# A two-layer hybrid trunk: elementwise products moved between engines, a recursion's last level on quarter blocks, waits filled and reordered

## What was changed

- GpSimd's products in SBUF go to other engines: the broadcast of `a` to ScalarE; `xdt`, `xdd`, `dxs`, the cosine product of the rotation, r*k and the difference with `v_first` to VectorE. The factor `r_k` goes into the 8-column operand `hsel`.
- The first level's mask of the recursion is made by VectorE (`LT0`); levels 1 to 4 stay on GpSimd; level 5 has none.
- The last level works on 64x64 blocks: the lower left quarter's products alone, and the result is copied instead of added.
- Residues are placed between a sum of squares and the wait for GpSimd's root of it; others are moved by one place.
- VectorE's wait for the whole table of constants stands just ahead of the segments of the SSD, no more at the start of the layer.
- In the merge, the first branch opens its four banks in two pairs, and the residue of quarter 23 comes after `ml`.

```diff
+        hsel = sm(8)
...
                     for c in range(CT):
-                        m = mm(b[:, 8 * tt + 2 * c:8 * tt + 2 * c + 2], w_rk[:, c, tt * P:(tt + 1) * P], cst("headsel"),
+                        m = mm(b[:, 8 * tt + 2 * c:8 * tt + 2 * c + 2], w_rk[:, c, tt * P:(tt + 1) * P], hsel[:, 2 * c:2 * c + 2],
                                start=True, stop=True)
...
                 for v in range(LEVELS):
                     for g in range(2):
 
-                        need(pe, "LTm", l, 12 * tt + 2 * v + g + 1)
+                        if v == 0:
+                            need(pe, "LT0", l, 2 * tt + g + 1)
+                        elif v < LEVELS - 1:
+                            need(pe, "LTm", l, 8 * tt + 2 * (v - 1) + g + 1)
                         if v == 0:
                             need(pe, "Xi", l, 2 * tt + g + 1)
                         else:
                             need(pe, "Xu", l, 10 * tt + 2 * (v - 1) + g + 1)
                         b = open_bank(pe, "A", ("P1", l, tt, v, g), "P1", l, 12 * tt + 2 * v + g + 1)
                         for i in range(4):
-                            m = mm(b[:, i * P:(i + 1) * P], w_LT[:, 4 * g + i, :], w_X[:, 4 * g + i, :],
-                                   start=True, stop=True)
+                            if v < LEVELS - 1:
+                                m = mm(b[:, i * P:(i + 1) * P], w_LT[:, 4 * g + i, :], w_X[:, 4 * g + i, :],
+                                       start=True, stop=True)
+                            else:
+
+                                m = mm(b[0:64, i * 64:(i + 1) * 64], w_AT[0:64, 4 * g + i, 0, 64:P],
+                                       w_X[0:64, 4 * g + i, 0:64], start=True, stop=True)
                         full(m, ("P1", l, tt, v, g))
...
                         for i in range(4):
-                            xt, p1 = w_XT[:, 4 * g + i, :], w_P1[:, 4 * g + i, :]
-                            lhs, rhs = (xt, p1) if v < LEVELS - 1 else (p1, xt)
-                            m = mm(b[:, i * P:(i + 1) * P], lhs, rhs, start=True, stop=True)
+                            if v < LEVELS - 1:
+                                m = mm(b[:, i * P:(i + 1) * P], w_XT[:, 4 * g + i, :], w_P1[:, 4 * g + i, :],
+                                       start=True, stop=True)
+                            else:
+                                m = mm(b[0:64, i * 64:(i + 1) * 64], w_P1[64:P, 4 * g + i, 0:64],
+                                       w_XT[64:P, 4 * g + i, 64:P], start=True, stop=True)
                         full(m, name)
...
                         i = key[1]
                         need(pe, "yl", l, i + 1)
                         names = [("br", l, i, half, tt) for half in range(2) for tt in range(TT)]
-                        bs = [open_bank(pe, "A", name, "brprod", l, 4 * i + j + 1) for j, name in enumerate(names)]
+                        bs = [None] * 4
+                        for j in range(4) if i else ():
+                            bs[j] = open_bank(pe, "A", names[j], "brprod", l, 4 * i + j + 1)
                         late = (2, 3) if i == 2 else ()
-                        for q in range(4):
+                        if i == 0:
+                            for js in ((0, 1), (2, 3)):
+                                for j in js:
+                                    bs[j] = open_bank(pe, "A", names[j], "brprod", l, j + 1)
+                                for q in (0, 1):
+                                    for j in js:
+                                        last_one = branch_product(bs[j], n0 + q, q, j)
+                                    if js[0]:
+                                        up(last_one, "q_used")
+                        for q in range(2 if i == 0 else 0, 4):
                             if q not in late:
                                 for j, b in enumerate(bs):
                                     last_one = branch_product(b, n0 + q, q, j)
...
                     b = bank(act, ("xbc", l, j))
                     up(copy(s_raw[:, 2 * j:2 * j + 2, 3:3 + T], b[:, :].rearrange("p (c t) -> p c t", c=2)), "xbc_raw")
                     highs(l, 6 + 2 * j)
+                    if j == 0:
+                        need(act, "dt_done", l, 2)
+                        for tt in range(TT):
+                            up(copy(s_ab[:, 8 * tt:8 * tt + 8, :], over(a_tok[:, 8 * tt:8 * tt + 8], P)), "a_bcast")
                     if j < 3:
                         highs(l, 7 + 2 * j)
...
                     for v in range(LEVELS):
                         for g in range(2):
                             b = bank(act, ("P1", l, tt, v, g))
-                            up(copy(w_P1[:, 4 * g:4 * g + 4, :], b[:, :].rearrange("p (h n) -> p h n", h=4)), "P1")
+                            if v < LEVELS - 1:
+                                up(copy(w_P1[:, 4 * g:4 * g + 4, :], b[:, :].rearrange("p (h n) -> p h n", h=4)), "P1")
+                            else:
+                                up(copy(w_P1[64:P, 4 * g:4 * g + 4, 0:64],
+                                        b[0:64, 0:256].rearrange("p (h n) -> p h n", h=4)), "P1")
                             if v:
                                 b = bank(act, ("XTC", l, tt, v - 1, g))
                                 up(copy(w_XT[:, 4 * g:4 * g + 4, :], b[:, :].rearrange("p (h n) -> p h n", h=4)), "XTc")
...
+                dve.wait_ge(sem("const"), 16)
                 for tt in range(TT):
                     segment(2 * tt)
                     segment(2 * tt + 1)
                     lows(l, 14 + 2 * tt)
                     masked(tt)
+                    if tt:
+                        for t2 in range(TT):
+                            need(dve, "xs_tok", l, t2 + 1)
+                            up(TTo(h8(s_xdt[:, t2, :]), h8(s_xs[:, t2, :]), over(dt_tok[:, 8 * t2:8 * t2 + 8], DH),
+                                   ALU.mult), "xdt")
+                        need(dve, "cs_exp", l, 1)
+                        own(dve, "xdt")
+                        up(TTo(h8(s_xdd), h8(s_xdt[:, 0, :]), over(ecs[:, 8:16], DH), ALU.mult), "xdd")
                     weights(2 * tt)
                     lows(l, 15 + 2 * tt)
                     weights(2 * tt + 1)
+                for tt in range(TT):
+                    up(TTo(h8(s_dx[:, tt, :]), h8(s_xs[:, tt, :]), over(row("dskip"), DH), ALU.mult), "dxs")
                 need(dve, "zsig", l, 2)
                 lows(l, 20)
...
                         own(dve, "yo_used")
-                    need(dve, "dxs", l, tt + 1)
+                    own(dve, "dxs")
                     up(TTo(y, s_dx[:, tt, :], bank(dve, ("yd", l, tt))[:, :], ALU.add), "yd_used")
...
                     up(V.tensor_reduce(g2[:, 0:2], s_sq.rearrange("p (g n) -> p g n", g=2), AX.X, ALU.add), "ssm_ss")
+                    lows(l, 21 + 2 * tt)
                     need(dve, "ssm_rstd", l, tt + 1)
                     up(TTo(y.rearrange("p (g n) -> p g n", g=2), y.rearrange("p (g n) -> p g n", g=2),
                            over(g2r[:, 0:2], 256), ALU.mult), "yssm")
...
                 for j in range(4):
+                    need(dve, "qraw", l, j + 1)
+                    s = slice(2 * j, 2 * j + 2)
+                    up(TTo(r_qk[:, s, :], r_raw[:, s, :], rep(cst("cos"), 2), ALU.mult), "qcos")
                     b = bank(dve, ("rot", l, j))
                     up(TTo(r_t, b[:, :].rearrange("p (c t) -> p c t", c=2), rep(cst("sin"), 2), ALU.mult), "rot_used")
                     own(dve, "rot_used")
-                    need(dve, "qcos", l, j + 1)
+                    own(dve, "qcos")
                     up(TTo(r_qk[:, 2 * j:2 * j + 2, :], r_qk[:, 2 * j:2 * j + 2, :], r_t, ALU.add), "qkT")
                     own(dve, "qkT")
                     if j % 2:
...
                     up(V.tensor_reduce(r8[:, 0:8], r_sq.rearrange("p (h n) -> p h n", h=8), AX.X, ALU.add), "ret_ss")
+                    lows(l, 35 if tt == 0 else 38)
                     need(dve, "ret_rstd", l, tt + 1)
                     step(TTo(yh, yh, over(r8r[:, 0:8], DH), ALU.mult))
                     up(TTo(y, y, r_g[:, tt, :], ALU.mult), "yret")
...
-                lows(l, 44)
+                lows(l, 43)
+                for c in range(CT):
+                    up(TS(hsel[:, 2 * c:2 * c + 2], cst("headsel"), col(l, "rk", c), None, ALU.mult), "dve_step")
                 need(dve, "kkr", l, 1)
                 step(TTo(c1024(kk), c1024(kk), c1024(sq), ALU.mult))
                 step(TTo(c1024(w_b), c1024(kk), c1024(w_a), ALU.mult))
@@ -1991,10 +2040,11 @@
                 ct = lambda ap: ap.rearrange("p c (t n) -> p (c t) n", t=TT)
                 up(STT(ar[:, :, 0, :], ct(kk), -1.0, e1[:, :, 0, :], ALU.mult, ALU.mult), "ar")
                 up(TTo(ar[:, :, 1, :], ct(w_xm[:, 0:4, :]), e1[:, :, 1, :], ALU.mult), "ar")
-                lows(l, 45)
+                lows(l, 44)
                 up(TTo(c1024(w_k), c1024(k), c1024(w_e2), ALU.mult), "kb")
```

(55 more changed lines are left out.)

## The computation

```python
for layer in range(DEPTH):                     # DEPTH = 2
    h = rms_norm(x, norm1_w[layer])
    p_rw, p_ssm, p_ret, gate_logits = ...      # h @ w_in[layer], by columns
    y_rw, v_first = rwkv7_mix(p_rw, ...)       # state = state*w_t + sa*b_t + v_t*k_t, over the tokens
    y_ssm = mamba2_mix(p_ssm, ...)             # xs*dt, A*dt, chunks of 128 tokens, + d_skip*xs
    y_ret = retention_mix(p_ret, positions)    # rotary(q), rotary(k): t*cos -/+ t'*sin
    merged = None
    for i, y_b in enumerate((y_rw, y_ssm, y_ret)):
        gate = sigmoid(gate_logits[..., i*1024:(i+1)*1024])
        term = gate * (y_b @ w_branch[layer, i])
        merged = term if merged is None else merged + term
    x = x + merged @ w_out[layer]
    h2 = rms_norm(x, norm2_w[layer])
    x = x + (swiglu(h2, ...) if layer % 2 == 0 else moe_swiglu(h2, ...))
# inside rwkv7_mix
    bonus = sum(r_h * k_h * r_k, -1) * v_h
    v = v + (v_first - v) * sigmoid(v0 + (v @ v_down) @ v_up)      # layer 1 only
```

## Baseline

| | |
|---|---|
| time, median of 3 runs | 2118.5 us (2117.22 to 2118.84) |
| profiled execution, own time | 2120.23 us |
| its span in the profile | 2118.0 us |
| busy: TensorE / VectorE / ScalarE / GpSimd | 2000.0 / 1612.4 / 1255.4 / 147.4 us |
| chain that ended last | TensorE 75%, VectorE 13%, issue 6%, ScalarE 4%, GpSimd 1%, DMA 1% |

### Its profile

How to read it: one execution, slowest core, us unless ns; L and a number is a source line. 1 busy time by engine, 2 the same in 40 slices (tenths; PEclk the granted TensorE clock), 3 DMA queues, 4 the chain that set the end, 5 groups by cost and what they waited for, 6 DMA issues and landing times.

```text
span 2118.0 us, 29594 instructions
## 1 busy us (share of the span) xinstructions
PE 2000.0 (94%) x10924; PEld 1720.6 (81%) x10924; DVE 1612.4 (76%) x1841; ACT 1255.4 (59%) x1484; POOL 147.4 (7%) x131
## 2 busy tenths in 40 slices
PE   7998999989989997999889999999999999999996
PEld 7897988789979886988668888788887888788785
DVE  5768546655547776456579999999998999899996
ACT  4544335344445443245358777787877778787784
POOL 0211330000000302330000000000000000000000
PEclk9999999999999998999979999999999999999998
DMA  7342115435453242016439999898998989899992
GB/s 250 135 160 80 41 41 217 169 132 198 149 178 120 100 160 80 1 41 238 144 142 374 324 369 362 323 372 326 367 354 325 371 326 369 310 363 361 342 378 105
DMA packets 212833, 486.89 MB, mean 230 GB/s; under 512 B 10528, under 2 KB 14752, under 8 KB 212544
## 3 DMA queue, kind: packets, MB, share of 16 engines
q1 hardware_dynamic: 207936, 481.37, 62.9%
q10 hardware_dynamic: 4736, 3.40, 0.6%
HBM read 483.69 MB, written 1.05 MB: 229 GB/s over the span
## 4 chain that ended last, share of the span: by engine, by line
PE 75%; DVE 13%; issue 6%; ACT 4%; POOL 1%; DMA 1%; DVEq 0%; SPq 0%; POOLq 0%; ACTq 0%
PE bank L1258 8%; PE bank L1260 8%; PE bank L1259 8%; PE bank L1251 4%; PE bank L1253 4%; PE bank L1252 4%; DVE split L2347 3%; PE bank L610 2%; PE bank L951 2%; PE bank L973 2%; PE bank L1140 2%; PE bank L1143 2%; PE bank L1142 2%; PE bank L611 2%; PE bank L612 2%
## 5 line engine op out<-in xcount | busy, mean ns | idle before, releaser
L2347 DVE TENSOR_TENSOR split<-slab,split 128x1024 fp32r<-128x1024 f32 x672 | 800.3, 1224 | 50.2 <-ACT split L1738 30.4
L1738 ACT CAST split<-slab 128x1024 fp32r<-128x1024 f32 x672 | 698.4, 1051 | 156.5 <-PE bank L1260 97.3
L1258 PE MATMUL bank<-split 128*128 128x512 f32 x896 | 357.9, 399 | 13.9 <-DVE split L2347 13.8
L1260 PE MATMUL bank<-split 128*128 128x512 f32 x896 | 351.9, 393 | 0.0
L1259 PE MATMUL bank<-split 128*128 128x512 f32 x896 | 350.9, 392 | 0.0
L2065 DVE TENSOR_TENSOR split<-slab,split 128x1024 fp32r<-128x1024 f32 x122 | 148.3, 1224 | 137.0 <-ACT split L1619 136.3
L1619 ACT CAST split<-slab 128x1024 fp32r<-128x1024 f32 x122 | 126.9, 1049 | 171.3 <-PE bank L1143 60.9
L1258 PEld LDWEIGHTS bank<-split 128*128 128x128 f32 x896 | 169.5, 189 | 51.6 <-DVE split L2347 17.5
L1436 ACT CAST slab_r<-slab 128x1024 fp32r<-128x1024 f32 x116 | 121.2, 1052 | 143.6 <-PE bank L599 99.9
L1260 PEld LDWEIGHTS bank<-split 128*128 128x128 f32 x896 | 169.3, 189 | 36.8
L1259 PEld LDWEIGHTS bank<-split 128*128 128x128 f32 x896 | 169.8, 189 | 33.5
(11 more groups left out here) (355 smaller groups left out, 3581.7 us busy)
## 6 DMA issues: line engine op xcount, KB each, us to landing
slab<-in_moe_wg SPq DMA_DIRECT2D x112, 1024.0 KB, 7.0
slab<-in_moe_wu SPq DMA_DIRECT2D x112, 1024.0 KB, 7.1
slab<-in_moe_wd SPq DMA_DIRECT2D x112, 1024.0 KB, 7.0
slab<-in_w_in SPq DMA_DIRECT2D x32, 2048.0 KB, 7.9
slab<-in_w_branch SPq DMA_DIRECT2D x6, 2048.0 KB, 8.1
slab<-in_ffn_wg SPq DMA_DIRECT2D x5, 2048.0 KB, 7.7
slab<-in_ffn_wu SPq DMA_DIRECT2D x5, 2048.0 KB, 7.7
slab<-in_ffn_wd SPq DMA_DIRECT2D x5, 2048.0 KB, 7.7
```

The lines of the kernel that those rows point to most:

```text
L1258: mm(out[:, :], e_xh[:, par, kt, :], hi[:, ws], start=kt == 0, stop=False)
L1260: m = mm(out[:, :], e_xh[:, par, kt, :], lo[:, ws], start=False, stop=kt == KT - 1)
L1738: up(copy(ring(i)[0], e_raw[h % RAW][:, (i % 2) * QUARTER:(i % 2 + 1) * QUARTER]), "m_hi")
L2347: up(TTo(lo, e_raw[h % RAW][:, (i % 2) * QUARTER:(i % 2 + 1) * QUARTER], plain(hi), ALU.subtract), "m_lo")
```

## Measured

Run time went down by 1.5%.

The kernel after takes 2085.1 us (median of 4 runs, 2082.5 to 2089.5), the one before 2118.7 us (4 runs, 2117.2 to 2118.9): a ratio of 0.9845, with a 95% interval of 0.9833 to 0.9857. The change takes off 33.6 us, twice the 15 us of the forecast and outside its range.

What follows compares the result with a forecast made beforehand. The prediction took nearly full TensorE in the two layers' mixers as the bound; start 4, last level 6 and regained TensorE time 5 us sum to 15 us off 2118.5, so 2103.5 us, range 2095 to 2113.

Steps and rivals of the forecast that it cites:

- VectorE's account: Mixers of both layers: some 9 us a layer of new VectorE work, about paid for by the slowing that mostly goes.
- the 9 us a layer of added VectorE work: Mixers: seven to nine operations of 0.69 us, two of 1.15 us and the four masks, some 9 us a layer.
- the end of the slowing: VectorE in the mixers: with GpSimd's products gone its slowing mostly goes, which about pays for the new work.
- two signs of the slowing: VectorE before: two like operations take 1464 and 693 ns; the residue means 1337 ns against 1.14 us for the shortest.
- the 1.14 us: Length of the shortest residue in the chain, set against the residues' mean of 1337 ns.
- The start: Load of the constants, until 21.6 us: moving the wait back lets the first residues run earlier, 4 us won.
- The last level: Recursion: 64x64 weights and half-width moving side take half the time for 16 products; 1.5 us a level, four give 6 us.
- The order: Mixers and merge: residues inside root waits, earlier XTi and reordered merge regain TensorE 2.5 us a layer, 5 us in all.
- the earlier masked matrix: Mixers: the earlier XTi, counted with the residues' places and the reordered merge in one term of 5 us.
- The strongest way to the other side: VectorE's additions delay residues, slowing not GpSimd's: 18 us of work, half exposed, outweigh the last level; 2124 us; slower 0.03.

## Review

### Why the prediction had the right sign and half the size

**The main cause.** The products and copies that GpSimd made in SBUF beside VectorE held VectorE up, and through its residues TensorE. With only these products moved off GpSimd the kernel takes 2100.9 us instead of 2116.9 (14.2 us less by the ratio), and TensorE's idle time goes from 118.0 to 101.1 us. With them put back into the kernel after, it takes 22.5 us more. With products of constants added on GpSimd that nobody waits for, it takes 27.3 us more, and a VectorE operation of 692 ns takes 1452 ns, while TensorE's waits for GpSimd stay at 4.9 us. In the trace before, a product of 1.2 us on VectorE beside one on GpSimd takes 3.43 us and ends 1.09 us after GpSimd's. The Trainium skill, page "SBUF — State Buffer", section "Who interferes with whom", says that a VectorE instruction with two SBUF inputs contends with a GpSimd instruction that reads SBUF, that the shared ports are an exclusive lock, and that one with at most one SBUF input, outside the two-port performance modes, does not contend. The traces agree: the addition of a PSUM bank to an SBUF tile ran in 688 ns before, also while GpSimd made a mask, and the addition of two SBUF operands in 1464 ns. The other large part is the order of the merge, at most some 12 us.

**VectorE's account was the step that failed.** The forecast said that the 9 us a layer of added VectorE work and the end of the slowing would about cancel, so its sum holds no term for the products that left GpSimd; they brought 14 to 16 us by themselves. The new work was 11.6 us a layer (23.3 us in the two; the items that the forecast lists add up to 9.9 to 11.3 us, not 9). Even so VectorE's busy time fell by 15.6 us, which leaves some 37 us of slowing that ended. The residues alone fell from 153.9 us to 139.0 us for 116 of them (1352 to 1220 ns each), the two 3.43 us products to 1.22 us each, and the eight additions of the unit matrix from 1464 and 1272 ns in the two layers to 692 ns. The forecast had seen two signs of the slowing, the 1464 ns operation and the mean of the residues, but never added it up. Nor did it compare like with like for the residues: the 1.14 us that it set against their mean is a piece of the chain, which leaves out the overlap of back-to-back operations, and the undisturbed length is 1.22 us.

**The clock was left out of the sum.** The forecast summed idle time and work. The granted clock rose from 0.971 to 0.978 between the two profiles, by the estimate above 15.6 us of a span of 2.1 ms, and about 12 us by the median of all executions of the kernel after. In the last stretch of the mixers of layer 0 TensorE had the same 106 records and no idle time to speak of, and took 18.33 us at full clock instead of 23.19 us at 0.78; in the stretch ahead of it it had idled for 4.5 us in 34.6 before, 3.3 us in 34.0 after. It also went the other way: one stretch earlier, 26.67 us at 0.87 after the change against 23.45 us at 1.00. The Trainium skill, page "TensorE: Matmul & The Clock Gate", section "What's actually happening", says that the clock has two states, half and full, set by how busy the engine has been recently. Over whole spans the traces agree in direction (118.0 us idle at 0.971, 98.0 at 0.978), but not one for one: with the last level full the idle time was 98.4 us and the clock 0.973. What makes the clock fall at one place and not at another was not tested.

**The start: 4 us forecast, about 3 us by itself and nothing beside the moved products.** The wait for the constants was on the chain, and VectorE idled 5.7 us on it. With the wait moved, the first residue starts at 17.70 us instead of 21.59, but TensorE's first projection starts at 21.11 us instead of 21.10, and the first one with all three products at 26.27 instead of 26.41. TensorE was busy all that time with the products for `dt`, 6.87 us up to 21 us. What the earlier residues give shows only behind that. TensorE's first product with the broadcast of `a` starts at 50.53 us before. It starts at 47.55 us with the constants' wait moved and the products on GpSimd, at 46.92 and 47.30 us in two kernels with the products moved and the wait at its old place, and between 46.20 and 47.08 us in three kernels with both. Each change alone cures the same 3 us, a part of it idle time and a part clock (0.94 from 22 us on before, 1.00 after), so together they give them once.

**The last level: 6 us forecast, 3.4 us in the trace.** The forecast took the small products for half as long as the full ones; eight of them (sixteen records) take 1.44 us instead of 2.06, and the level 3.76 instead of 4.61 us. With the level full again the kernel takes 6.8 us more (5.3 by the ratios), and the rest of that is clock. That this is near the forecast of 6 us is luck.

**The order: 5 us forecast together with the earlier masked matrix.** The residues inside the waits for the roots give nothing that can be measured: without them the kernel takes 2085.2 us, with them 2085.1. The merge is worth more than the whole term: with its order put back too, 2098.5 us. TensorE's waits there for ScalarE's eviction (2.9 us) and for the residues of the merged rows (4.8 to 2.6 us) are 5.1 us. The rest is mostly clock, and why the merge's order should move the clock by that much isn't settled: between 235 and 315 us, ahead of the merge, the profile with the old order has a clock of 0.87 and the one with the new order 0.94, where both kernels run the same code. Part of the 12 us may thus be the clock's own spread.

**The strongest way to the other side,** that added VectorE work would outweigh everything and give 2124 us, did not come. It asked that the slowing be not GpSimd's, and the added idle products on GpSimd show that it is: they slow VectorE in a kernel in which nothing else was changed.

The parts don't add up: undone one by one they cost 6.8, 22.5 and 13.4 us, 42.7 us for a change of 33.6. The start is one overlap between them, and the clock's loss does not add either.

### What to carry to other kernels

Ahead of any count of VectorE work, list the operations with two operands in SBUF on VectorE and the ones on GpSimd that run at the same time. What GpSimd's operation still has to run when VectorE's turn comes is time of VectorE as well, whether or not somebody waits for the result: 2.2 us of one of 3.44 us and 1.7 us of one of 2.76 us here. Compare like operations one by one rather than by means, as 1464 against 693 ns, and add the differences up. Where TensorE is near full, clock can come back with idle time that goes away (0.3 to 0.8 us for each us in these kernels), so widen the range on the side of the gain. And before two gains are added, ask whether they end the same wait.

### What the runs showed of the hardware

The hold-up is complete and not a sharing: the two operations of VectorE at 188.40 and 191.75 us ended 1.09 and 1.08 us after the end of the GpSimd operation that was running beside them, whatever its length (3.44 and 2.76 us). It goes both ways. In the kernel with the idle products on GpSimd, four of them and four VectorE operations take turns from 185 us on: VectorE's take 2.08 to 2.11 us instead of 1.22, each ending 1.08 us after GpSimd's, and GpSimd's take 1.93 to 2.13 us, where one beside shorter VectorE work takes 1.53 us.

An operation that reads a PSUM bank and one SBUF tile is not held up. The second of these two masks on GpSimd ends at 220.66 us in the kernel before. VectorE's addition starts 0.30 us ahead of that and takes 0.69 us, as all twenty of its kind between 22 and 345 us do (688 ns in the mean):

```profile
218.52 2.14 POOL L2457 TENSOR_TENSOR arena<-arena,const 128x512 f32<-128x512 f32 x2 [2.50 <-PE bank L951]
...
220.36 0.69 DVE L2099 TENSOR_TENSOR arena<-arena,bank 128x512 f32<-128x512 f32 x1 [3.80 <-PE bank L973]
```

But an operation with one SBUF tile and a column of factors is. Beside GpSimd's copy in the kernel before, two of them take 2.25 us, and without the copy 0.62 us in the kernel after:

```profile
30.05 2.83 POOL L2408 COPY arena<-small 128x2048 f32<-128x2048 f32 x1 [8.32 <-DVE small L1829]
...
31.05 2.25 DVE L1839 TENSOR_SCALAR arena<-arena,pcol 128x256 f32<-128x256 f32 x2
```

```profile
30.02 0.62 DVE L1870 TENSOR_SCALAR arena<-arena,pcol 128x256 f32<-128x256 f32 x2 [0.33 <-ACT arena L1491]
```

The time of one and the same kernel moves with the granted clock: among runs of the kernel before one took 2110.45 us at a clock of 0.975 and one 2121.26 us at 0.969, and of the kernel after one took 2082.5 us at 0.978 and one 2089.5 us at 0.975. A difference of 5 us between two kernels of this kind is within what single executions of one kernel differ by.

Products of 64x64 blocks are cheaper than those with only a moving side of 64 columns: sixteen records, two for each float32 product, took 1.44 us, against 1.90 us for sixteen with weights of 128x128 and 64 moving columns, and 2.06 us for the full ones.
